# Where the gate weights are split in two: ScalarE and VectorE against GpSimd

## The chip, the cores and the metric

One Trainium2 chip, one of its cores. The time is what the device takes for one launch of the whole program, in microseconds (us). Engines are called by their names or as the profile prints them: PE is TensorE (PEld its weight loads), DVE is VectorE, ACT is ScalarE, POOL is GpSimd, SP is SyncE, which here only starts transfers.

## The reference, cut to what matters

The program is one layer of a diffusion backbone on 512 latent and 256 context tokens, D_MODEL = 2048, all in float32. Four token mixers each give 512 channels (BRANCH_W) per token. The stage that is changed merges them:

```python
h = rms_norm(x, norm_mix) * (1 + sc1) + sh1
..., gates = split_proj(h @ w_in)            # gates: the last 4 * 2048 columns of w_in
def merge(branches, gates_raw, w_branch, w_out):
    g = sigmoid(gates_raw).reshape(b, n, 4, D_MODEL)
    y = g[..., 0, :] * (branches[0] @ w_branch[0])
    for i in range(1, 4):
        y = y + g[..., i, :] * (branches[i] @ w_branch[i])
    return y @ w_out
```

Beside it, in the same stage, runs the rest of the modulation, `silu(c) @ w_ada + b_ada` for 8192 of its columns.

## The kernel before, in words

The stage that matters is called the gate stage here. It makes 64 blocks of 128 gate channels each: block n belongs to branch i = n % 4, and four blocks in a row make one slice of 128 output channels. Its buffers have two halves, and block n uses half k = n % 2.

Every product is made of split numbers. A float32 weight tile is written as a high part in the rounded type fp32r (WHI) and a low part, raw minus high (WLO); the same was done for the activations (HHI, HLO; OTHI, OTLO). A product is then three matmuls of 128x128 by 128x512: high by high, high by low, low by high (L702 to L704).

For block n the work is this, engine by engine, each engine in the order given:

- SP (L416 to L429) loads in pairs of blocks. First the two raw gate tiles, RAW[k], 1 MB each (`w_raw`, L421); each waits for gw_lo, that is, until the tile that stood in that half has been split. Then, for each of the two blocks: b_ada's row (L426) and the branch tile WB[k], 256 KB (L427), once the blocks two earlier have left PE; and the modulation's tile WADA, 1 MB (`w_ada_sb`, L429), which has one buffer only and waits for ada_tap, until VectorE has used up the tile of the block before. All these are in one queue and are issued in this order.
- PE (L750 to L772): 48 matmuls of the gate (after gw_lo), 12 of the branch (after wb_lo), and four short ones that fold the modulation's sum over partitions and add its bias (L770, L771, after ada_tap).
- ScalarE (L1078 to L1098): the high part of the branch tile (L1081), the sigmoid of the gate (L1084), then **the high part of the gate tile of block n + 2** (L1087), then the copy of the modulation row to its stage (L1090) and its transfer out; after every fourth block the transfer of y.
- VectorE (L1410 to L1435): the low part of the branch tile (L1412), the 16 steps of the modulation, one multiply (L1418) and 15 multiply-adds of 128x128 with two tensors of SBUF each (L1421; below they are called taps), gate times branch (L1425, the branch's product from PSUM), the sum y (L1429, L1432), then **the low part of the gate tile of block n + 2** (L1435).
- GpSimd does nothing in this stage.

The 16 taps are chained by a semaphore, each waits for the one before. Both engines' loops have 7 turns of eight blocks and an eighth turn written out, since the last two blocks have no tile n + 2 to split.

The first two gate tiles are loaded when the neighbourhood attention starts. ScalarE makes their high parts at that place, ahead of its part of the attention (L1062 to L1064); VectorE makes their low parts behind it (L1401 to L1403). The engines meet at barriers (`meet`, all four compute engines) before and behind the attention. GpSimd's helper `high` (L1651) makes a high part as raw times one, from two tensors of SBUF; it and the subtraction of L1663 were used by GpSimd for the weights of the neighbourhood attention's own projection.

Of the kernel before, what the change touches and what calls it, by code (L numbers as in the profile page):

```python
# [13 lines left out]
F32 = mybir.dt.float32  # L14
F32R = mybir.dt.float32r
ACT = mybir.ActivationFunctionType
ALU = mybir.AluOpType
# [9 lines left out]
KT = D // P  # L27
# [44 lines left out]
def build_layer(nc, a, out):  # L72

    with ExitStack() as ctx:
        base = (nc.sbuf_base + 63) // 64 * 64

        def at(name, offset, shape, dtype=F32):
            return nc.alloc_sbuf_tensor_at(name, shape, dtype, offset=base + offset)

        def sem(name):  # L80
            return ctx.enter_context(nc.semaphore(name))
# [87 lines left out]
        RAW = at("w_raw", M_HT + 32768, [P, 2, KT, P])  # L169
        WLO = at("w_lo", M_RING + 32768, [P, 2, KT, P], F32R)  # L170
        WHI = at("w_hi", M_RING + 49152, [P, 2, KT, P], F32R)
# [83 lines left out]
        NBLK = 12  # L255
# [12 lines left out]
        def slot_filled(eng, load):  # L268
# [34 lines left out]
        raw_in, ada_in = [sem("raw_in0"), sem("raw_in1")], sem("ada_in")  # L303
        gate_ps, gate_set, br_ps, gated, yt_add, ada_tap, ada_ps, stage_set, w_hi, w_lo, gw_lo, hh_hi, hh_lo = (
            sem(n) for n in ("gate_ps", "gate_set", "br_ps", "gated", "yt_add", "ada_tap", "ada_ps",
                             "stage_set", "w_hi", "w_lo", "gw_lo", "hh_hi", "hh_lo"))
# [58 lines left out]
        def meet(eng, who):  # L365

            k = rounds["n"][who] = rounds["n"].get(who, 0) + 1
            eng.drain().then_inc(arrive, 1)
            eng.wait_ge(arrive, 4 * k)
# [536 lines left out]
        def _(act):  # L906
# [152 lines left out]
                act.wait_ge(proj_done, nav_done(t))  # L1059
                act.copy(NV[:, t, :], PS[:, 2 + t, :]).then_inc(evac[0], 1)  # L1060
            meet(act, "act")
            for k in range(2):  # L1062
                act.wait_ge(raw_in[k], 16 * (NBLK // 2 + 1))
                act.copy(WHI[:, k, :, :], RAW[:, k, :, :]).then_inc(w_hi, 1)  # L1064
            attend(na)
            meet(act, "act")

# [4 lines left out]
                act.sem_inc(y_out[k], 16)  # L1072
            for i in range(NB):
                act.copy(OTHI[:, i, :, :], OT[:, i, :, :]).then_inc(hh_hi, 1)

            def gate_blocks(q, final):
                for b in range(8):
                    n, k = 8 * q + b, b % 2  # L1078
                    act.wait_ge(wb_in[k], 64 * q + 16 * (b // 2 + 1))
                    act.wait_ge(br_ps, n + 1)  # L1080
                    act.copy(WBHI[:, k, :, :], WB[:, k, :, :]).then_inc(wb_hi, 1)  # L1081
                    act.wait_ge(gate_ps, n + 1)
                    act.wait_ge(yt_add, n + 1)
                    act.activation(SG[:, k, :], PS[:, k, :], ACT.Sigmoid).then_inc(gate_set, 1)  # L1084
                    if not (final and b >= 6):
                        act.wait_ge(raw_in[k], 64 * q + 16 * ((b + 2) // 2 + 1 + NBLK // 2))
                        act.copy(WHI[:, k, :, :], RAW[:, k, :, :]).then_inc(w_hi, 1)  # L1087
                    act.wait_ge(ada_ps, n + 1 + 2)
                    act.wait_ge(stage_out[k], 64 * q + 16 * (b // 2 + 1))
                    act.copy(STAGE[0:1, k, :], PS[0:1, 4 + k, 0:P]).then_inc(stage_set, 1)  # L1090
                    act.wait_ge(stage_set, n + 1 + 2)
                    act.dma_start(ada_dram.rearrange("(a n) -> a n", a=1)[:, bass.ds(n * P, P)],
                                  STAGE[0:1, k, :]).then_inc(stage_out[k], 16)
                    if b % 4 == 3:
                        j = b // 4
                        act.wait_ge(yt_add, n + 1 + 2)
                        act.dma_start(y_dram[bass.ds(2 * q + j, 1), :, :].rearrange("a p n -> p (a n)"),
                                      YS[:, j, :]).then_inc(y_out[j], 16)  # L1098

            with act.Fori(0, KT // 2 - 1) as q:  # L1100
                gate_blocks(q, False)
            gate_blocks(KT // 2 - 1, True)
            meet(act, "act")

            def squares(c):
# [61 lines left out]
        def _(dve):  # L1167
            tt, ts, stt = dve.tensor_tensor, dve.tensor_scalar, dve.scalar_tensor_tensor
# [12 lines left out]
            for v in range(2):  # L1181
                dve.wait_ge(ada_col, v + 1)
                b = COL[:, Q_BADA + v * KT:Q_BADA + (v + 1) * KT].unsqueeze(2).to_broadcast([P, KT, 2])
# [13 lines left out]
            for n, gr in enumerate(pieces):  # L1197
                b = gr["b"] + (4 if gr["name"] == "xbc2" else 0)
# [22 lines left out]
            q = Steps(dve, dt_dve)  # L1221
# [176 lines left out]
            dve.sem_inc(ada_tap, 16)  # L1398
            dve.sem_inc(gated, 2)
            dve.sem_inc(yt_add, 2)  # L1400
            for k in range(2):  # L1401
                dve.wait_ge(w_hi, NBLK + 1 + k)
                tt(WLO[:, k, :, :], RAW[:, k, :, :], WHI[:, k, :, :].bitcast(F32), ALU.subtract).then_inc(gw_lo, 1)  # L1403
            for i in range(NB):
                dve.wait_ge(hh_hi, KT + i + 1)
                tt(OTLO[:, i, :, :], OT[:, i, :, :], OTHI[:, i, :, :].bitcast(F32), ALU.subtract).then_inc(hh_lo, 1)

            def gate_blocks(q, final):
                for b in range(8):
                    n, k = 8 * q + b, b % 2  # L1410
                    dve.wait_ge(wb_hi, n + 1)
                    tt(WBLO[:, k, :, :], WB[:, k, :, :], WBHI[:, k, :, :].bitcast(F32), ALU.subtract).then_inc(wb_lo, 1)  # L1412
                    dve.wait_ge(ada_in, 16 * n + 16)
                    dve.wait_ge(ada_ps, n + 1)
                    for c in range(KT):
                        w, col = WADA[:, c, :], CSIL[:, c, 0:1]
                        if c == 0:
                            ts(ADACC[:, k, :], w, col, None, ALU.mult).then_inc(ada_tap, 1)  # L1418
                        else:
                            dve.wait_ge(ada_tap, 16 * n + 16 + c)  # L1420
                            stt(ADACC[:, k, :], w, col, ADACC[:, k, :], ALU.mult, ALU.add).then_inc(ada_tap, 1)  # L1421
                    dve.wait_ge(gate_set, n + 1 + 2)
                    dve.wait_ge(br_ps, n + 1 + 2)
                    y = YS[:, b // 4, :]
                    tt(SG[:, k, :], SG[:, k, :], PS[:, 2 + k, :], ALU.mult).then_inc(gated, 1)  # L1425
                    dve.wait_ge(gated, n + 1 + 2)
                    if b % 4 == 0:
                        dve.wait_ge(y_out[b // 4], 16 * q + 16)
                        dve.tensor_copy(y, SG[:, k, :]).then_inc(yt_add, 1)  # L1429
                    else:  # L1430
                        dve.wait_ge(yt_add, n + 2)
                        tt(y, y, SG[:, k, :], ALU.add).then_inc(yt_add, 1)  # L1432
                    if not (final and b >= 6):
                        dve.wait_ge(w_hi, n + 3 + NBLK)
                        tt(WLO[:, k, :, :], RAW[:, k, :, :], WHI[:, k, :, :].bitcast(F32), ALU.subtract).then_inc(gw_lo, 1)  # L1435

            with dve.Fori(0, KT // 2 - 1) as q:
                gate_blocks(q, False)
            gate_blocks(KT // 2 - 1, True)
            meet(dve, "dve")  # L1440

            def add_projection(c):
# [68 lines left out]
            k = Steps(dve, topk)  # L1511
# [86 lines left out]
        def _(pool):  # L1598
            tt = pool.tensor_tensor
# [14 lines left out]
            n = 0  # L1614
# [36 lines left out]
            def high(w, raw, k, count):  # L1651

                pool.wait_ge(raw_in[k], 16 * count)
                tt(w, raw, ones.unsqueeze(1).to_broadcast([P, KT, P]), ALU.mult).then_inc(w_hi, 1)

            def split(n):

                k = n % 2
                if n >= 2:
                    pool.wait_ge(proj_done, blk_done(n - 2))  # L1660
                high(WHI[:, k, :, :], NRAW[k][:, :, :], k, n // 2 + 1)
                pool.wait_ge(w_hi, n + 1)
                tt(WLO[:, k, :, :], NRAW[k][:, :, :], WHI[:, k, :, :].bitcast(F32), ALU.subtract).then_inc(w_lo, 1)  # L1663
# [11 lines left out]
            def load_bias(h):  # L1675
                for rr in range(2):
                    pool.dma_start(NBIAS[rr * GRID_W:(rr + 1) * GRID_W, h % 2, :, :],
                                   a["rpb_win"][:, h, 1 - rr:16 - rr, :]).then_inc(bias_in, 16)
# [6 lines left out]
            for h in range(HEADS):  # L1685
                if h >= 2:
                    pool.wait_ge(att_raw, NT * (h - 1))
                    load_bias(h)
                    pool.wait_ge(bias_in, 32 * (h + 1))
                tt(NBIAS[:, h % 2, :, :], NBIAS[:, h % 2, :, :],  # L1690
                   CST[:, K_NAM:K_NAM + GRID_W].unsqueeze(1).to_broadcast([P, 15, GRID_W]), ALU.add).then_inc(bias_set, 1)
                if h == 1:
                    for n in range(6, NBLK):
                        split(n)
                    meet(pool, "pool")
            meet(pool, "pool")
            meet(pool, "pool")

            pool.memset(WR[:, :, :], 0.0).then_inc(wr_zero, 1)
# [96 lines left out]
```

## Time and profile before

| | |
|---|---|
| time, median of 3 runs | 3383.14 us (3378.14 to 3383.19) |
| the profiled execution's own time | 3383.14 us |
| its span in the profile | 3381.2 us |
| PE busy | 3005.5 us (89%) |
| DVE busy | 1210.5 us (36%) |
| ACT busy | 504.5 us (15%) |
| POOL busy | 230.1 us (7%), 109 instructions |
| HBM traffic, mean over the span | 202 GB/s |

Busy shares are means over stages that are limited by different things. The gate stage runs from about 1057 us to 2110 us of the span, nearly a third of it. The columns of a window row are the busy time and the count of instructions of each engine, then the clock that TensorE was granted, as a share of full speed, the share of time that the 16 DMA engines were busy, and what they moved in GB/s. A row of the chain of waits gives a start in us from the start of the span, a duration in us, and the work or transfer that everything behind it waited for. A timeline row gives start, duration, engine, line, operation and tiles, and in brackets the idle time ahead of it with what ended that.

### The profile page before, as it was taken

How to read it: one execution, taken by the hardware profiler on the slowest of the kernel's cores; microseconds unless marked ns; L12 is line 12 of the kernel's file. 1: busy time of each engine (PE TensorE's matmuls, PEld its weight loads, DVE VectorE, ACT ScalarE, POOL GpSimd, SP SyncE). 2: the span in 40 equal slices, each digit the busy share in tenths (PEclk: the TensorE clock that was granted, in tenths of full speed). 3: DMA queues.
4: the chain of work that ended last, by engine and by line, in shares of the span. 5: the costliest groups of instructions: out<-in, count | busy, mean ns of one | idle time of the engine just before them, and what ended most of it. 6: DMA issues, size and time to landing. Idle time of an engine off the chain costs nothing.

```text
span 3381.2 us, 31817 instructions
## 1 busy us (share of the span) xinstructions
PE 3005.5 (89%) x12106; PEld 1813.1 (54%) x12106; DVE 1210.5 (36%) x2144; ACT 504.5 (15%) x720; POOL 230.1 (7%) x109
## 2 busy tenths in 40 slices
PE   4699999878977999999999999895999999999996
PEld 3355444447745777777777777783333333333332
DVE  1022034560046565656556565435021121112013
ACT  2100102120023122222212121221000000000001
POOL 0000021345510000000000000001000000000000
PEclk7599999989998999999999999997999999999999
DMA  7911210212112555555555655623799999999996
GB/s 257 327 48 52 81 41 16 80 25 74 52 47 60 148 148 157 137 155 142 150 155 146 155 132 154 241 85 162 308 392 422 406 405 422 405 405 409 418 398 288
DMA packets 447711, 685.09 MB, mean 203 GB/s; under 512 B 8160, under 2 KB 377184, under 8 KB 395808
## 3 DMA queue, kind: packets, MB, share of 16 engines
q1 hardware_dynamic: 441712, 666.74, 56.1%
q0 software_dynamic: 1488, 9.57, 0.8%
q10 hardware_dynamic: 4448, 7.90, 0.6%
q8 instruction: 45, 0.74, 0.1%
q14 instruction: 18, 0.15, 0.0%
HBM read 672.08 MB, written 12.09 MB: 202 GB/s over the span
## 4 chain that ended last, share of the span: by engine, by line
PE 51%; DMA 23%; DVE 18%; issue 3%; ACT 3%; SPq 1%; POOL 1%; DVEq 0%; ACTq 0%; POOLq 0%; PEldq 0%
DVE ada_acc L1421 10%; PE ps L855 9%; DMA w_raw<-in_w_in 8%; PE ps L531 6%; PE ps L885 6%; PE ps L534 6%; DMA w_ada_sb<-in_w_ada 5%; DMA ring<-in_w_up 5%; PE ps L895 3%; PE ps L832 3%; DMA ring<-in_w_ada 2%; PE ps L788 2%; ACT w_hi L1087 2%; PE ps L789 2%; PE ps L790 2%
## 5 line engine op out<-in xcount | busy, mean ns | idle before, releaser
L702 PE MATMUL ps<-h_hi,w_hi 128*128 128x512 f32 x1152 | 475.2, 413 | 13.5 <-POOL w_lo L1663 9.0
L855 PE MATMUL ps<-ring,xs_t 128*64 128x512 f32 x2048 | 447.0, 594 | 32.8 <-DMA ring<-in_w_up 31.6
L703 PE MATMUL ps<-h_lo,w_hi 128*128 128x512 f32 x1152 | 465.2, 404 | 0.0
L704 PE MATMUL ps<-h_hi,w_lo 128*128 128x512 f32 x1152 | 463.0, 402 | 0.0
L1421 DVE SCALAR_TENSOR_TENSOR ada_acc<-w_ada_sb,csil,ada_acc 128x128 f32<-128x128 f32 x960 | 337.9, 352 | 34.1
L855 PEld LDWEIGHTS ps<-ring,xs_t 128*64 128x64 f32 x2048 | 144.5, 137 | 333.7 <-issue 276.1
L702 PEld LDWEIGHTS ps<-h_hi,w_hi 128*128 128x128 f32 x1152 | 226.3, 196 | 72.3 <-POOL w_lo L1663 9.9
L704 PEld LDWEIGHTS ps<-h_hi,w_lo 128*128 128x128 f32 x1152 | 225.8, 196 | 50.3
L703 PEld LDWEIGHTS ps<-h_lo,w_hi 128*128 128x128 f32 x1152 | 226.7, 197 | 46.4
L885 PE MATMUL ps<-ring,hid_t 128*64 128x512 f32 x1024 | 222.8, 593 | 13.2 <-DMA ring<-in_w_down 7.7
L1435 DVE TENSOR_TENSOR w_lo<-w_raw,w_hi 128x2048 fp32r<-128x2048 f32 x62 | 141.9, 2289 | 201.3 <-ACT w_hi L1087 201.3
L1560 DVE TENSOR_TENSOR hid<-hid,ps 128x1024 f32<-128x1024 f32 x8 | 9.8, 1221 | 469.5 <-PE ps L855 469.5
L531 PE MATMUL ps<-hT,ring 128*128 128x512 f32 x384 | 169.5, 600 | 1.4 <-DVE hT L1192 1.4
L534 PE MATMUL ps<-ring,hT 128*128 128x512 f32 x384 | 166.5, 593 | 0.0
L885 PEld LDWEIGHTS ps<-ring,hid_t 128*64 128x64 f32 x1024 | 74.8, 137 | 156.1 <-issue 142.0
L1087 ACT CAST w_hi<-w_raw 128x2048 fp32r<-128x2048 f32 x62 | 118.2, 1906 | 251.1 <-DMA w_raw<-in_w_in 251.1
L895 PE MATMUL ps<-xs,p_gate_t 128*128 128x512 f32 x256 | 116.7, 615 | 20.8 <-DVE xs L1572 20.8
L531 PEld LDWEIGHTS ps<-hT,ring 128*128 128x128 f32 x384 | 73.8, 193 | 90.1 <-issue 87.7
L534 PEld LDWEIGHTS ps<-ring,hT 128*128 128x128 f32 x384 | 72.4, 190 | 88.0 <-issue 87.9
L832 PE MATMUL ps<-h,p_sel 128*128 128x512 f32 x256 | 113.5, 602 | 1.4 <-DVE p_sel L1538 1.4
L788 PE MATMUL ps<-wo_hi,y_hi 128*128 128x512 f32 x256 | 101.3, 396 | 15.1 <-DVE y_lo L1458 13.9
L702 PE MATMUL ps<-o_hi,w_branch_hi 128*128 128x512 f32 x256 | 101.4, 396 | 3.1 <-DVE w_branch_lo L1412 2.9
(337 smaller groups left out, 3204.4 us busy)
## 6 DMA issues: line engine op xcount, KB each, us to landing
ring<-in_w_gate SPq DMA_DIRECT2D x64, 2048.0 KB, 13.0
ring<-in_w_up SPq DMA_DIRECT2D x64, 2048.0 KB, 16.4
ring<-in_w_down SPq DMA_DIRECT2D x64, 2048.0 KB, 25.8
w_raw<-in_w_in SPq DMA_DIRECT2D x64, 1024.0 KB, 9.1
w_ada_sb<-in_w_ada SPq DMA_DIRECT2D x64, 1024.0 KB, 6.0
ring<-in_w_ada SPq DMA_DIRECT2D x16, 2048.0 KB, 17.9
ring<-in_w_in SPq DMA_DIRECT2D x12, 2048.0 KB, 9.4
w_branch_sb<-in_w_branch SPq DMA_DIRECT2D x64, 256.0 KB, 4.8
```

What stands on the lines that cost most here:

```text
L531: mm = pe.matmul(o, w, x, start=k == 0, stop=k == KT - 1)
L534: mm = pe.matmul(o, token_cols(k, gr["t"])[:, 0, :], RING[:, s:s + 2, k, :], start=k == 0, stop=k == KT - 1)
L702: pe.matmul(o, w_hi_, hi, start=start, stop=False)
L703: pe.matmul(o, w_hi_, lo, start=False, stop=False)
L704: return pe.matmul(o, w_lo_, hi, start=False, stop=stop)
L788: pe.matmul(o, hi, OHI[:, n % 2, k, :], start=first, stop=False)
L832: mm = pe.matmul(PS[:, 4 + c, :], PSEL[:, t, :], H2[:, t, c * 512:(c + 1) * 512], start=t == 0, stop=t == NT - 1)
L855: mm = pe.matmul(PS[64 * e:64 * e + 64, 2 * (l // 8) + half, :], XST[:, k, 64 * e:64 * e + 64], w[:, e, kk, half * 512:(half + 1) * 512], ...
L885: mm = pe.matmul(PS[64 * e:64 * e + 64, c, :], HIDT[:, f, 64 * e:64 * e + 64], w[:, e, c * 512:(c + 1) * 512], start=f == 0, stop=f == FF ...
L895: pe.matmul(PS[:, 4 + g % 4, :], PGT[:, t * P:(t + 1) * P], XS[:, c * 512:(c + 1) * 512], start=True, stop=True).then_inc(sc_ps, 1)
L1087: act.copy(WHI[:, k, :, :], RAW[:, k, :, :]).then_inc(w_hi, 1)
L1421: stt(ADACC[:, k, :], w, col, ADACC[:, k, :], ALU.mult, ALU.add).then_inc(ada_tap, 1)
```

## The change

The split of the gate tiles moves to GpSimd as a whole. ScalarE's loop loses the high part (L1087, and L1062 to L1064 ahead of the attention), VectorE's loop loses the low part (L1435, and L1401 to L1403). GpSimd makes the high parts of tiles 0 and 1 at the end of its part of the attention stage, their low parts behind the barrier, and then, in a loop of 31 turns of two blocks, for each n from 2 to 63: wait until PE is through with the branch product of block n - 2 (br_ps), wait for the raw tile, high part, low part. Both other engines' loops become plain loops of eight turns. SP's and PE's programs are unchanged.

```diff
@@ ScalarE
             meet(act, "act")
-            for k in range(2):
-                act.wait_ge(raw_in[k], 16 * (NBLK // 2 + 1))
-                act.copy(WHI[:, k, :, :], RAW[:, k, :, :]).then_inc(w_hi, 1)
             attend(na)
...
                     act.activation(SG[:, k, :], PS[:, k, :], ACT.Sigmoid).then_inc(gate_set, 1)
-                    if not (final and b >= 6):
-                        act.wait_ge(raw_in[k], 64 * q + 16 * ((b + 2) // 2 + 1 + NBLK // 2))
-                        act.copy(WHI[:, k, :, :], RAW[:, k, :, :]).then_inc(w_hi, 1)
@@ VectorE
-            for k in range(2):
-                dve.wait_ge(w_hi, NBLK + 1 + k)
-                tt(WLO[:, k, :, :], RAW[:, k, :, :], WHI[:, k, :, :].bitcast(F32), ALU.subtract).then_inc(gw_lo, 1)
...
                         tt(y, y, SG[:, k, :], ALU.add).then_inc(yt_add, 1)
-                    if not (final and b >= 6):
-                        dve.wait_ge(w_hi, n + 3 + NBLK)
-                        tt(WLO[:, k, :, :], RAW[:, k, :, :], WHI[:, k, :, :].bitcast(F32), ALU.subtract).then_inc(gw_lo, 1)
@@ GpSimd
+            for k in range(2):
+                high(WHI[:, k, :, :], RAW[:, k, :, :], k, NBLK // 2 + 1)
             meet(pool, "pool")
+
+            def low(k, count):
+                pool.wait_ge(w_hi, count)
+                tt(WLO[:, k, :, :], RAW[:, k, :, :], WHI[:, k, :, :].bitcast(F32), ALU.subtract).then_inc(gw_lo, 1)
+
+            for k in range(2):
+                low(k, NBLK + 1 + k)
+            with pool.Fori(1, 32) as q:
+                for k in range(2):
+                    n = 2 * q + k
+                    pool.wait_ge(br_ps, n + 1)
+                    high(WHI[:, k, :, :], RAW[:, k, :, :], k, q + 1 + NBLK // 2)
+                    low(k, n + 1 + NBLK)
```

## Rows read from the trace of the kernel before

**Rows 1.** Windows: 500 us of the gate stage, and 2 us behind an idle stretch.
```profile
1200.00:1700.00 500.00, 470.80 (x1967) 376.50 (x1967) 296.75 (x618) 109.21 (x129) 0.00 (x0) 0.96 0.57 148
2124.00:2126.00 2.00, 2.00 (x6) 1.52 (x5) 1.92 (x1) 0.05 (x1) 0.00 (x0) 0.50 1.05 385
```

**Rows 2.** Waits in 1200:2000: who waited for whom, us in total, times, longest.
```profile
SPq L429 <- DVE ada_acc L1421: 490.9, 49, 11.0
```

**Rows 3.** Waits in 1200:2000, compute engines.
```profile
DVE w_lo L1435 <- ACT w_hi L1087: 152.8, 24, 7.6
...
PE ps L770 <- DVE ada_acc L1421: 49.6, 24, 3.0
```

**Rows 4.** The chain that ended last, from the neighbourhood attention to the last pair.
```profile
974.72 1.90 ACT w_hi L1064
...
1078.26 8.69 DMA w_raw<-in_w_in
...
1701.42 8.32 DMA w_raw<-in_w_in
...
1720.63 6.34 DMA w_ada_sb<-in_w_ada
...
1733.94 8.72 DMA w_raw<-in_w_in
...
2060.25 8.74 DMA w_raw<-in_w_in
```

**Rows 5.** SyncE's queue, two weight loads of the modulation, timeline.
```profile
1688.23 0.55 SPq L429 DMA_DIRECT2D w_ada_sb<-in_w_ada  x1
...
1700.24 0.55 SPq L429 DMA_DIRECT2D w_ada_sb<-in_w_ada  x1
```

**Rows 6.** Groups of instructions in 1080:2060: xcount | busy us, mean ns | idle before.
```profile
L1421 DVE SCALAR_TENSOR_TENSOR ada_acc<-w_ada_sb,csil,ada_acc 128x128 f32<-128x128 f32 x900 | 316.8, 352 | 32.0
...
L1435 DVE TENSOR_TENSOR w_lo<-w_raw,w_hi 128x2048 fp32r<-128x2048 f32 x60 | 137.3, 2289 | 196.6 <-ACT w_hi L1087 196.6
...
L1412 DVE TENSOR_TENSOR w_branch_lo<-w_branch_sb,w_branch_hi 128x512 fp32r<-128x512 f32 x60 | 41.1, 686 | 8.8 <-ACT w_branch_hi L1081 8.6
...
L1081 ACT CAST w_branch_hi<-w_branch_sb 128x512 fp32r<-128x512 f32 x60 | 37.3, 622 | 32.9 <-ACT ada_stage L1090 23.8 <-issue 9.0
```

**Rows 7.** TensorE in order of time, four places of the gate stage.
```profile
1703.55 0.50 PE L702 MATMUL ps<-h_hi,w_hi 128*128 128x512 f32 x1
...
1714.65 0.50 PE L702 MATMUL ps<-o_hi,w_branch_hi 128*128 128x512 f32 x1
...
1721.49 0.50 PE L702 MATMUL ps<-h_hi,w_hi 128*128 128x512 f32 x1
...
2109.31 0.48 PE L771 MATMUL ps<-b_ada_row,cst 1*128 1x128 f32 x2
```

**Rows 8.** TensorE after an idle stretch of 13.9 us, timeline.
```profile
2123.73 0.76 PE L788 MATMUL ps<-wo_hi,y_hi 128*128 128x512 f32 x1 [13.93 <-DVE y_lo L1458]
...
2128.95 0.40 PE L788 MATMUL ps<-wo_hi,y_hi 128*128 128x512 f32 x1
```

**Rows 9.** GpSimd in order of time, beside the grouped-query attention.
```profile
702.19 4.83 POOL L1654 TENSOR_TENSOR w_hi<-na_raw,cst 128x2048 fp32r<-128x2048 f32 x1
...
716.71 4.75 POOL L1663 TENSOR_TENSOR w_lo<-na_raw,w_hi 128x2048 fp32r<-128x2048 f32 x1
```

**Rows 10.** VectorE in the same stretch and just behind it.
```profile
704.40 3.03 DVE L1375 TENSOR_SCALAR pg<-pg,sg 128x768 f32<-128x768 f32 x1
...
722.95 0.62 DVE L1375 TENSOR_SCALAR pg<-pg,sg 128x768 f32<-128x768 f32 x1
```

**Rows 11.** GpSimd and VectorE together, behind the output projection.
```profile
2321.18 4.53 POOL L1704 TENSOR_TENSOR h<-h,shift 128x2048 f32<-128x2048 f32 x1 [4.49 <-DVE h L1473]
2322.22 5.64 DVE L1473 SCALAR_TENSOR_TENSOR h<-x_new,small,scale 128x2048 f32<-128x2048 f32 x1
```

**Rows 12.** VectorE at the start of the neighbourhood attention.
```profile
967.81 0.15 DVE L1368 TENSOR_SCALAR sn<-sn 128x1 f32<-128x1 f32 x1
```

More of the change, by code:

```diff
@@ L1074, in _ @@
                 act.copy(OTHI[:, i, :, :], OT[:, i, :, :]).then_inc(hh_hi, 1)
-            def gate_blocks(q, final):
+            with act.Fori(0, KT // 2) as q:
                 for b in range(8):
@@ L1098, in gate_blocks @@
                                       YS[:, j, :]).then_inc(y_out[j], 16)
-            with act.Fori(0, KT // 2 - 1) as q:
-                gate_blocks(q, False)
-            gate_blocks(KT // 2 - 1, True)
             meet(act, "act")
@@ L1406, in _ @@
                 tt(OTLO[:, i, :, :], OT[:, i, :, :], OTHI[:, i, :, :].bitcast(F32), ALU.subtract).then_inc(hh_lo, 1)
-            def gate_blocks(q, final):
+            with dve.Fori(0, KT // 2) as q:
                 for b in range(8):
@@ L1432, in gate_blocks @@
                         tt(y, y, SG[:, k, :], ALU.add).then_inc(yt_add, 1)
-                    if not (final and b >= 6):
-                        dve.wait_ge(w_hi, n + 3 + NBLK)
-                        tt(WLO[:, k, :, :], RAW[:, k, :, :], WHI[:, k, :, :].bitcast(F32), ALU.subtract).then_inc(gw_lo, 1)
-            with dve.Fori(0, KT // 2 - 1) as q:
-                gate_blocks(q, False)
-            gate_blocks(KT // 2 - 1, True)
             meet(dve, "dve")
```

## The prediction

> **What bounds the kernel now.** I read first the busy table and the slices, then the windows of the gate stage. In 500 us of it PE is busy for 94%, VectorE for 59%, and the DMA engines for 57% at 148 GB/s: nothing is at its limit except, seemingly, PE [rows 1]. But busy durations of matmuls overlap. In order of time, a block's 48 gate matmuls take 1714.65 - 1703.55 = 11.1 us, 0.231 us each [rows 7]; 12 branch matmuls are then 2.8 us, and from the end of the taps to the next gate go 0.86 us (1721.49 against 1720.63, [rows 4, 7]). That is 14.8 us a block, 29.6 us a pair. The pair takes longer: the raw load of the first pair of the loop starts at 1078.26 and that of the last at 2060.25, 30 intervals of 32.73 us [rows 4]. So 3.1 us of a pair are not PE's.
>
> The chain of waits says whose they are: it hardly names PE in this stage. It goes round once per pair through a raw load (8.32 us), both splits, 16 taps, the load of the modulation tile (6.34 us), 16 taps, and the next raw load [rows 4]. VectorE waits in its queue for the high part, 152.8 us in 24 pairs [rows 3], since the low part of tile n + 2 stands ahead of the next block's taps; and SP waits for the taps before it issues WADA, with the next raw loads behind it in its queue [rows 2]. PE then waits for the taps at the end of every second block, 49.6 us in 24 [rows 3].
>
> **What the change takes away.** ScalarE's cast (1.9 us a block) and VectorE's subtraction (2.29 us, [rows 6]) go, and with them the link "raw tile landed, so VectorE may go on to the next taps". If nothing else happened, PE would bound the pair at 29.6 us.
>
> **What it adds.** GpSimd gets two operations a block. It did the same two on the same shapes before: four in a row, high, low, high, low, from 702.19 to 716.71 + 4.75 = 721.46, 19.3 us together [rows 9]. That is 9.6 us in a block of 14.8 us, so GpSimd alone keeps up. The question is what VectorE does meanwhile. Four places show it. While GpSimd ran those four, VectorE's scaling of 128x768 in SBUF took 3.03 us, and 0.62 us as soon as GpSimd was done [rows 10]. Behind the output projection a scalar_tensor_tensor with two SBUF tensors began at 2322.22 while GpSimd ran from 2321.18 to 2325.71, and ended at 2327.86: 2.15 us after GpSimd's end, which is its own length (2048 columns take VectorE 2.29 us, [rows 6]). So it did nothing at all until GpSimd was through [rows 11]. The taps are the same instruction on 128 columns, 0.352 us each [rows 6]. No row shows one of this size beside GpSimd: the bounds are no delay (0) and a wait for the whole GpSimd instruction, and I take the second, as the same form of instruction shows it at 16 times the width.
>
> The Trainium skill ("SBUF — State Buffer", section "SBUF: two separate sides") states it as a rule: VectorE and GpSimd share one pair of ports under an exclusive lock, taken for the whole instruction by whichever starts first, and a VectorE operation with two SBUF inputs needs it. By that rule the taps, the branch's low part and y would all be held; the trace agrees at 2322.22 (5.64 us), and no row shows it for a tap. The sum by this rule is the one below; by the lower bound, no delay, it is that of the first rival.
>
> **The pair after the change, step by step.** Let Z be the end of the taps of an odd block.
> - WADA of the even block is issued, lands, and its taps end: 1688.23 to 1700.24, 12.0 us [rows 5]. GpSimd is idle then. At Z + 12.0 SP issues WADA of the odd block, and 1.2 us later (1701.42 against 1700.24) the raw tiles of the next pair; the first lands after 8.3 us [rows 4], at Z + 21.5.
> - PE meanwhile does 0.9 us of short matmuls, the even gate and its branch. It has idled for over 10 us before (below), and then starts at the lower of its two clocks: behind an idle stretch of 13.9 us the granted clock is 0.50, 1.2 GHz [rows 1], and 12 matmuls take 2128.95 - 2123.73 = 5.2 us instead of 2.8 [rows 8], 2.4 us more. So the branch ends at Z + 0.9 + 13.5 + 2.8 = Z + 17.2. VectorE's gate product and y come behind it, and ScalarE's copy and cast (0.62 us, [rows 6]; some 1.4 us with the waits, an estimate) behind the short matmuls at Z + 18.1; then the branch's low part, 0.69 us. The odd taps start at about Z + 20.2.
> - At Z + 21.5 GpSimd starts. Three of the 16 steps are done. Its four operations take 19.3 us; VectorE gets in one tap at each of the three seams (in rows 9 and 10 it got in one instruction at each). At Z + 40.8 ten are left, 3.9 us at 0.39 each ((316.8 + 32.0) / 900, [rows 6]). The taps end at Z + 44.7.
>
> GpSimd's third operation also waits for PE's odd branch, at Z + 18.1 + 11.1 + 2.8 = Z + 32.0, about when its second ends (Z + 31.2): no more than 1 us. A pair thus takes 44.7 us against 32.73, 12.0 more, and PE, done at Z + 32.0, idles for nearly 13 of them: the stall has changed its cause and grown.
>
> **The sum**, against the profiled execution's own time, 3383.14 us, which is also the median of the runs:
> - 30 intervals by 12.0: +360.
> - The start: two low parts at 4.8 (19.3 / 4) instead of 2.29 us stand beside VectorE's low parts of the four branches, which need the same ports: +5.
> - The end: from the last raw load to the last short matmul it was 2109.8 - 2060.25 = 49.5 us [rows 4, 7]. Now: 31.5 to the end of the odd taps (44.7 - 13.2), then PE's last two blocks, 17.2 + 0.9 + 11.1 + 2.8 + 0.9 = 32.9: 64.4, +15.
> - The start of the neighbourhood attention: ScalarE waited there for two raw tiles and cast them until 974.72 + 1.90 = 976.6 [rows 4], while VectorE had its first maximum ready at 968.0 [rows 12]: -8.6. GpSimd's two high parts now fall into the end of that attention and hold VectorE's scalings there as in [rows 10], 1 to 2 us each: +3.
> - Code: ScalarE's and VectorE's second copies of the loop body fall away; neither stood in a wait, 0.
>
> Sum: 360 + 5 + 15 - 8.6 + 3 = +374; 3757 us.
>
> **Rivals.**
> - Faster: the small taps slip past GpSimd. The point of decision: without the slow clock the odd taps would start at Z + 17.8 and are wanted by Z + 29.6, 5.7 us of slack besides their 6.1. If GpSimd's 19.3 us hold them for less than that, PE bounds the pair at 29.6: 31 pairs by -3.1, and -8.6: 3278 us. Against it stands [rows 11]. The pair is even with before at a hold of 8.8 us, less than two of the four operations.
> - VectorE keeps the ports: its next tap asks 0.04 us after the last (32.0 / 900, [rows 6]), and if it always went first, GpSimd would start at Z + 26 and PE would wait for the low part. The pair would lie between 31.6 (PE with its slow start) and 36 us: some 3345 to 3490 us, near 3400. For it: the taps come densely. Against it: in [rows 9, 10] one VectorE instruction got in per seam.
> - The hold without the slow clock: then PE's even block ends 2.4 us earlier, six more taps are done ahead of GpSimd, and the pair takes 42.2 us: 3757 - 32 x 2.4 = 3680 us.
> - Slower still: GpSimd's loop has counted waits in registers, which it never had before. At 0.5 us for each of its four operations in a pair: +62, 3819 us.
>
> **Chances.** The hold as summed 0.54 (3757), without the slow clock 0.21 (3680), GpSimd's loop dearer 0.10 (3819), VectorE first 0.10 (near 3400), taps untouched 0.05 (3278). The forecast is 3757. The range runs from 3650, below the third rival, to 3825; it leaves out the two cheap cases, 0.15, and little above. What a measurement here can tell from no change is 0.2%, 7 us. Faster: the 0.05 and a third of the VectorE-first case, 0.08; same 0.01; slower 0.91.
>
> **What the changed profile would show.** Right: a raw load every 44 to 45 us; the taps' mean duration far above 0.352 us, since a few of them (four in a pair) last some 4.8 us; GpSimd 4.6 to 4.9 us an operation, busy for about 600 us more; PE waiting for the taps about 12 us a pair, 0.50 of clock behind it; SP's wait for the taps longer. Wrong: taps at 0.352 throughout and a pair below 31 us; or GpSimd operations of 6 us and more, stretched by taps that go first; or PE at full clock behind its wait. The attention should start its softmax about 8 us earlier whatever the rest does. The forecast would be off in size if the raw tile landed much earlier or later than 8.3 us after its issue, since that decides how many taps are still to do when GpSimd takes the ports.

## The result, and the profile after

| | before | after |
|---|---|---|
| time, median | 3383.16 us (3378.14 to 3383.7, 4 runs) | 3706.88 us (3702.98 to 3709.9, 4 runs) |
| span in the profile | 3381.2 us | 3703.7 us |
| PE busy | 3005.5 us (89%) | 3045.2 us (82%) |
| DVE busy | 1210.5 us | 1606.1 us |
| ACT busy | 504.5 us | 391.6 us |
| POOL busy | 230.1 us | 817.8 us |

The ratio is 1.0958 (95% interval 1.0942 to 1.0973): slower by 323.7 us. The forecast was 3757 us, in a range of 3650 to 3825.

VectorE was given less to do and is busy for 396 us more. The groups of the whole run after the change (count, busy us, mean ns) say why:

```profile
L1406 DVE SCALAR_TENSOR_TENSOR ada_acc<-w_ada_sb,csil,ada_acc 128x128 f32<-128x128 f32 x960 | 863.9, 900 | 34.1
...
L1632 POOL TENSOR_TENSOR w_hi<-w_raw,cst 128x2048 fp32r<-128x2048 f32 x64 | 293.9, 4593 | 766.1 <-DMA w_raw<-in_w_in 733.3 <-PE ps L704 32.6
L1680 POOL TENSOR_TENSOR w_lo<-w_raw,w_hi 128x2048 fp32r<-128x2048 f32 x64 | 293.0, 4580 | 43.6 <-ACTq L368 38.8
```

A tap takes 0.900 us on average where it took 0.352 [rows 6], and there are as many. GpSimd's operations take 4.6 us, a little less than the 4.8 of [rows 9]. The windows of the changed kernel, to be read beside [rows 1]:

```profile
1200.00:1700.00 500.00, 372.25 (x1502) 298.13 (x1500) 369.88 (x437) 42.18 (x76) 213.36 (x47) 0.85 0.44 114
1704.00:1706.00 2.00, 0.00 (x0) 0.00 (x0) 1.96 (x2) 0.00 (x0) 1.75 (x1) 0.50 0.00 0
1710.00:1712.00 2.00, 2.00 (x6) 1.58 (x5) 0.69 (x1) 0.62 (x1) 0.00 (x0) 0.50 1.16 328
```

In the same 500 us PE's matmuls fall from 1967 to 1502, and its granted clock from 0.96 to 0.85. Two short windows inside one pair show where that comes from: at 1704 us PE is idle and its clock is at 0.50, 1.2 GHz; at 1710 us it works again and still has 0.50. The same window, from 1 to 3 us behind the end of the wait, shows 0.50 behind each of the 31 long waits for the taps. Who waited for whom in 1200:2300 (us, times, longest; against [rows 3]):

```profile
POOL w_hi L1632 <- DMA w_raw<-in_w_in: 616.2, 26, 24.5
...
PE ps L770 <- DVE ada_acc L1406: 282.5, 25, 11.4
...
POOL w_hi L1632 <- PE ps L704: 27.9, 24, 2.1
```

PE waits for the taps 11.3 us a pair (282.5 / 25), where it was 2.1 (49.6 / 24). VectorE's wait for the high part is gone from the list, as the diff says, and PE never waits there for a low part of GpSimd. GpSimd itself mostly waits, for raw tiles.

SP's queue over one pair, with the first and the last raw load of the loop (start, duration of the issue):

```profile
1074.63 4.84 SPq L421 DMA_DIRECT2D w_raw<-in_w_in  x2
...
1707.86 0.55 SPq L429 DMA_DIRECT2D w_ada_sb<-in_w_ada  x1
...
1719.71 0.55 SPq L429 DMA_DIRECT2D w_ada_sb<-in_w_ada  x1
1720.89 4.60 SPq L421 DMA_DIRECT2D w_raw<-in_w_in  x2
...
1764.14 4.88 SPq L421 DMA_DIRECT2D w_raw<-in_w_in  x2
...
2369.25 4.93 SPq L421 DMA_DIRECT2D w_raw<-in_w_in  x2
```

From 1074.63 to 2369.25 there are 30 intervals of 43.15 us, against 32.73 before [rows 4]. The first of the loads of WADA at 1707.86 is the point called Z in the prediction. The four GpSimd operations of that pair, in order of time (in brackets the idle time ahead of it):

```profile
1729.27 4.64 POOL L1632 TENSOR_TENSOR w_hi<-w_raw,cst 128x2048 fp32r<-128x2048 f32 x1 [23.52 <-DMA w_raw<-in_w_in]
1733.98 4.60 POOL L1680 TENSOR_TENSOR w_lo<-w_raw,w_hi 128x2048 fp32r<-128x2048 f32 x1
1740.05 4.58 POOL L1632 TENSOR_TENSOR w_hi<-w_raw,cst 128x2048 fp32r<-128x2048 f32 x1 [1.46 <-PE ps L704]
1744.71 4.49 POOL L1680 TENSOR_TENSOR w_lo<-w_raw,w_hi 128x2048 fp32r<-128x2048 f32 x1
```

and the chain of waits in the same stretch, the odd block's taps one by one; the ones at 1739.15 and 1739.54 and three between 1749.38 and 1750.93, all 0.36 us, are left out:

```profile
1728.14 0.29 DVE ada_acc L1403
...
1728.46 0.36 DVE ada_acc L1406
...
1728.84 0.36 DVE ada_acc L1406
...
1729.23 4.83 DVE ada_acc L1406
...
1734.09 4.66 DVE ada_acc L1406
...
1738.77 0.36 DVE ada_acc L1406
...
1739.93 0.36 DVE ada_acc L1406
...
1740.31 4.48 DVE ada_acc L1406
...
1744.81 4.55 DVE ada_acc L1406
...
1749.38 0.36 DVE ada_acc L1406
...
1750.93 0.36 DVE ada_acc L1406
```

This is the whole case in eleven lines. Behind the multiply at 1728.14 two taps take 0.36 us. The third is issued at 1729.23, GpSimd's high part starts at 1729.27, and the tap ends at 1734.06, 0.15 us after that does. The next is held for the length of the low part. Then GpSimd waits 1.46 us for PE's branch and four taps run at 0.36 us. The third and fourth operation hold one tap each. The record of the first held tap starts 0.04 us ahead of the operation that holds it, so these start times do not tell which of the two will have to wait. PE, from the end of one odd block's taps to the end of the even branch, and the last instruction of the stage (timeline):

```profile
1707.88 0.80 PE L770 MATMUL ps<-ada_acc,cst 128*128 128x128 f32 x2 [11.29 <-DVE ada_acc L1406]
...
1725.30 0.38 PE L770 MATMUL ps<-ada_acc,cst 128*128 128x128 f32 x2
...
2432.56 0.48 PE L771 MATMUL ps<-b_ada_row,cst 1*128 1x128 f32 x2
```

### The profile page after: what moved, and what is told of

Same layout as the page of the kernel before. It is cut to its first block, busy times and chain, and to the rows that moved or that the text cites. A ratio compares the mean times of both kernels' runs of the same rounds, so it can differ in the third digit from the quotient of the medians.

```text
span 3703.7 us, 32159 instructions
## 1 busy us (share of the span) xinstructions
PE 3045.2 (82%) x12106; PEld 1845.7 (50%) x12106; DVE 1606.1 (43%) x2080; ACT 391.6 (11%) x658; POOL 817.8 (22%) x237
## 4 chain that ended last, share of the span: by engine, by line
PE 62%; DVE 25%; DMA 9%; issue 2%; ACT 2%; POOL 1%; ACTq 0%; SPq 0%; DVEq 0%; POOLq 0%; PEldq 0%
DVE ada_acc L1406 19%; PE ps L855 8%; PE ps L531 6%; PE ps L885 6%; PE ps L702 5%; PE ps L534 5%; PE ps L703 5%; PE ps L704 5%; DMA ring<-in_w_up 5%; PE ps L895 3%; PE ps L832 3%; DMA ring<-in_w_ada 2%; PE ps L788 2%; PE ps L790 2%; PE ps L789 2%
## 5 line engine op out<-in xcount | busy, mean ns | idle before, releaser
L1406 DVE SCALAR_TENSOR_TENSOR ada_acc<-w_ada_sb,csil,ada_acc 128x128 f32<-128x128 f32 x960 | 863.9, 900 | 34.1
L702 PE MATMUL ps<-h_hi,w_hi 128*128 128x512 f32 x1152 | 490.4, 426 | 14.6 <-POOL w_lo L1641 8.5
L703 PE MATMUL ps<-h_lo,w_hi 128*128 128x512 f32 x1152 | 477.3, 414 | 0.0
L704 PE MATMUL ps<-h_hi,w_lo 128*128 128x512 f32 x1152 | 474.4, 412 | 0.0
L1632 POOL TENSOR_TENSOR w_hi<-w_raw,cst 128x2048 fp32r<-128x2048 f32 x64 | 293.9, 4593 | 766.1 <-DMA w_raw<-in_w_in 733.3
L770 PE MATMUL ps<-ada_acc,cst 128*128 128x128 f32 x128 | 37.4, 384 | 354.6 <-DVE ada_acc L1406 354.6
L1680 POOL TENSOR_TENSOR w_lo<-w_raw,w_hi 128x2048 fp32r<-128x2048 f32 x64 | 293.0, 4580 | 43.6 <-ACTq L368 38.8
L702 PEld LDWEIGHTS ps<-h_hi,w_hi 128*128 128x128 f32 x1152 | 234.7, 204 | 77.9 <-issue 13.2
L770 PEld LDWEIGHTS ps<-ada_acc,cst 128*128 128x128 f32 x128 | 27.9, 248 | 370.5 <-DVE ada_acc L1406 364.5
L1410 DVE TENSOR_TENSOR gate<-gate,ps 128x512 f32<-128x512 f32 x64 | 43.8, 684 | 178.1 <-PE ps L704 178.1
L1550 DVE TENSOR_TENSOR xs<-ps,gate_row 128x512 f32<-128x512 f32 x32 | 19.9, 683 | 224.9 <-PE ps L885 224.9
```

The lines of the kernel that those rows point to most:

```text
L702: pe.matmul(o, w_hi_, hi, start=start, stop=False)
L703: pe.matmul(o, w_hi_, lo, start=False, stop=False)
L704: return pe.matmul(o, w_lo_, hi, start=False, stop=stop)
```

## The experiments

All times below are medians; those of the kernel before on the same chip were 3378.2 to 3379.9 us. The pair is the mean distance of the raw loads of SP, as above. Two theories were put against each other. **Port**: GpSimd's operations hold each VectorE instruction that reads two tensors of SBUF, so the taps are late. (These are not the only ones that are held: the scaling of [rows 10] reads one tensor and a column; see e8_memset.) **Latency**: the split simply takes longer on GpSimd (9.2 us a tile, one after the other, behind a wait for the branch), and PE gets its weights late.

**e1_psum_taps**, the changed kernel with the modulation's running sum in PSUM. The multiply writes there too, and now waits for the last tap of the block before; only the last tap writes to SBUF:

```diff
+                    acc = PS[:, 6, k * P:(k + 1) * P]
...
-                            stt(ADACC[:, k, :], w, col, ADACC[:, k, :], ALU.mult, ALU.add).then_inc(ada_tap, 1)
+                            stt(ADACC[:, k, :] if c == KT - 1 else acc, w, col, acc, ALU.mult, ALU.add).then_inc(ada_tap, 1)
```

> The changed kernel, only that the 16 steps of the modulation accumulate in PSUM (the last one writes to SBUF), so that each has one SBUF tensor instead of two; GpSimd's splits and all waits stay. Port theory (GpSimd's operations hold VectorE's instructions with two SBUF tensors): the taps are no longer held, their mean falls from 0.90 us to 0.3 to 0.45 us, the pair falls from 43.2 to about 35 us (y and the branch's low part are still held), 3440 to 3480 us. Latency theory (the split takes 9.2 us on GpSimd instead of 4.2 us and waits for the branch, and PE waits for it): the pair stays near 43 us, about 3700 us.

Measured: 3324.66 us, ratio to before 0.984 (0.9823 to 0.9858), 382 us less than the changed kernel, and 115 us below the forecast of 3440 to 3480; the pair is 30.74 us. Timeline rows of GpSimd and VectorE in one pair:

```profile
1603.10 4.65 POOL L1633 TENSOR_TENSOR w_hi<-w_raw,cst 128x2048 fp32r<-128x2048 f32 x1 [11.22 <-DMA w_raw<-in_w_in]
...
1605.30 0.35 DVE L1407 SCALAR_TENSOR_TENSOR ada_acc<-w_ada_sb,csil,ps 128x128 f32<-128x128 f32 x1
...
1607.83 4.55 POOL L1681 TENSOR_TENSOR w_lo<-w_raw,w_hi 128x2048 fp32r<-128x2048 f32 x1
...
1611.11 1.81 DVE L1418 TENSOR_TENSOR y_sum<-y_sum,gate 128x512 f32<-128x512 f32 x1
```

The tap at 1605.30 takes 0.35 us in the middle of a GpSimd operation that runs from 1603.10 to 1607.75. The sum y at 1611.11, with two tensors of SBUF, starts inside the next one and ends 0.54 us after that operation's end at 1612.38. The groups of VectorE in 1100:2000:

```profile
L1407 DVE SCALAR_TENSOR_TENSOR ps<-w_ada_sb,csil,ps 128x128 f32<-128x128 f32 x818 | 291.2, 356 | 29.2
L1397 DVE TENSOR_TENSOR w_branch_lo<-w_branch_sb,w_branch_hi 128x512 fp32r<-128x512 f32 x59 | 135.5, 2296 | 52.4 <-ACT w_branch_hi L1077 52.4
L1418 DVE TENSOR_TENSOR y_sum<-y_sum,gate 128x512 f32<-128x512 f32 x44 | 67.7, 1539 | 1.5
```

GpSimd was no faster (4.86 us a high part, 4.75 us a low part in that window), and all that was taken away was the taps' second SBUF tensor: what makes the pair 43.15 us is the port. Latency is the smaller limit behind it. With the taps out of the way PE waits for GpSimd's low part, 1.7 us a pair, in the same window:

```profile
PE ps L702 <- POOL w_lo L1681: 49.2, 29, 2.2
```

and the pair is 1.9 us longer than the 28.87 of e2_reorder below, where GpSimd does nothing. The pair came out 4 us shorter than expected, since y (1.54 us) and the branch's low part (2.30 us instead of 0.69) are still held but PE waits for neither.

**e1b_before_psum**, the same edit in the kernel before, as a control.

> Control: the kernel before with the same taps in PSUM, no work on GpSimd. Both theories: only the price of a tap changes. At 0.35 us a tap the time stays at 3383 us; 0.05 us more for each would be 2 x 16 x 0.05 = 1.6 us a pair, 50 us in all.

Measured: 3385.94 us, ratio 1.0016 (1.0006 to 1.0026); a tap in PSUM takes 0.356 us. So PSUM as such gives nothing, and what e1 gained it gained by being out of GpSimd's way.

**e5_double_low**, the changed kernel with each low part made twice:

```diff
+                    pool.wait_ge(w_hi, n + 1 + NBLK)
+                    tt(WLO[:, k, :, :], RAW[:, k, :, :], WHI[:, k, :, :].bitcast(F32), ALU.subtract).then_inc(xw_set, 1)
+                    pool.wait_ge(xw_set, 10 + n - 1)
                     low(k, n + 1 + NBLK)
```

> The changed kernel with each low part made twice in the loop (same values): two more GpSimd operations of 4.6 us a pair. Port theory: each holds one more tap for its whole length, the pair grows from 43.15 by 2 x 4.66 to about 52.5 us, 3980 to 4010 us. Latency theory: the even low part was ready some 14 us before PE wanted it, so the longer split hides and the time stays within 20 us of 3707.

Measured: 3950.74 us, ratio 1.1696 (1.1677 to 1.1716), 29 us below the forecast of 3980 to 4010. The pair is 51.19 us, 8.0 more than the changed kernel's; the mean tap in 1100:2200:

```profile
L1406 DVE SCALAR_TENSOR_TENSOR ada_acc<-w_ada_sb,csil,ada_acc 128x128 f32<-128x128 f32 x647 | 770.4, 1191 | 23.0
```

Latency does not explain this either: PE waits for the taps 19.6 us a pair (352.3 us in 18 waits of 1100:2000). The chain has six held taps in a pair (six of 4.48 to 4.65 us from 1442.40 on) where the changed kernel has four. The dose costs less than the 9.3 us that were forecast, because a tap that is held for 4.66 us would have taken 0.39 us anyway: 2 x (4.66 - 0.39) = 8.5.

**e8_memset**, the changed kernel with two GpSimd operations between the high and the low part that only write:

```diff
+                    for h in range(2):
+                        pool.memset(WLO[:, k, 8 * h:8 * h + 8, :].bitcast(F32), 0.0).then_inc(xw_set, 1)
+                    pool.wait_ge(xw_set, 10 + 2 * n - 2)
                     low(k, n + 1 + NBLK)
```

> The changed kernel with 2 x 1.05 us of memset (into the tile that the low part then overwrites) between each high and low part: GpSimd is busy 4.2 us a pair longer, but these operations only write. If only operations that read SBUF hold the taps: some ten taps run at 0.35 us beside the memsets, the taps end before the last low part, the pair falls to about 40 us, 3590 to 3640 us. If every GpSimd operation on SBUF holds them: the pair grows by 4.4 us, about 3840 us.

Measured: 3535.61 us, ratio 1.0466 (1.0448 to 1.0483): more work on GpSimd, and 171 us less than the changed kernel. The pair is 37.90 us. GpSimd in one pair, timeline:

```profile
1730.28 4.65 POOL L1632 TENSOR_TENSOR w_hi<-w_raw,cst 128x2048 fp32r<-128x2048 f32 x1 [15.31 <-DMA w_raw<-in_w_in]
1734.86 1.84 POOL L1690 MEMSET w_lo<- 128x1024 f32 x2
1736.87 4.50 POOL L1680 TENSOR_TENSOR w_lo<-w_raw,w_hi 128x2048 fp32r<-128x2048 f32 x1 [0.16 <-POOL w_lo L1690]
```

and the chain of waits there:

```profile
1720.57 6.03 DMA w_ada_sb<-in_w_ada
...
1730.43 4.65 DVE ada_acc L1406
...
1735.11 0.36 DVE ada_acc L1406
...
1736.27 0.36 DVE ada_acc L1406
...
1737.64 4.29 DVE y_sum L1417
```

The tap at 1730.43 is held to the end of the high part (1734.93). Then the memsets run from 1734.86 to 1736.70, and four taps run from 1735.11 on at 0.36 us each (the two at 1735.49 and 1735.88 are left out here). Then y is held by the low part for 4.29 us. So a GpSimd operation that reads SBUF holds a VectorE instruction with two SBUF inputs, and one that only writes does not hold it. The Trainium skill ("SBUF — State Buffer", section "SBUF: two separate sides") limits its rule for two-input operations to GpSimd operations that read SBUF; the trace agrees (0.36 us beside the memset, 4.65 us beside the read).

The memset is not harmless to everything. The multiply that opens each block's 16 steps reads one tensor of SBUF and a column and writes to SBUF, and it is held by a memset (timeline):

```profile
1746.30 1.84 POOL L1690 MEMSET w_lo<- 128x1024 f32 x2
1746.82 1.39 DVE L1403 TENSOR_SCALAR ada_acc<-w_ada_sb,csil 128x128 f32<-128x128 f32 x1
```

It takes 0.28 us where GpSimd is idle and ends here at 1748.21, 0.07 us behind the memsets; its mean in 1100:2000 is 0.94 us. In e1_psum_taps, where it writes to PSUM, it took 0.34 us inside a GpSimd operation (at 1617.89).

The time is 54 us below the forecast of 3590 to 3640. The trace shows how the gain feeds itself, though no run isolates it: PE waits for the taps 2.7 us a pair instead of 11.3 (64.1 us in 24 pairs of 1100:2000, and 81.3 us, 3.4 a pair, for GpSimd's low part), its even branch is done earlier, and the odd taps start as soon as WADA lands (6.03 us after 1720.57), not 8.4 us after the issue as in the changed kernel (1728.14 - 1719.71). Ten of 16 steps are then done when GpSimd begins, against three.

**e10_gate_wait**, the changed kernel with GpSimd's wait taken one product earlier:

```diff
-                    pool.wait_ge(br_ps, n + 1)
+                    pool.wait_ge(gate_ps, n - 1)
                     high(WHI[:, k, :, :], RAW[:, k, :, :], k, q + 1 + NBLK // 2)
```

> The changed kernel, but GpSimd's high part waits for the gate product of block n - 2 (gate_ps) instead of the branch product behind it: its third operation of a pair starts up to 1.5 us earlier. Port theory: VectorE used that wait for four taps and now does them behind, so the pair stays within 0.5 us of 43.15, 3690 to 3722 us. Latency theory: the pair is 1.5 us shorter, about 3660 us.

Measured: 3705.46 us, ratio 1.0975 (1.0956 to 1.0993); the pair is 43.17 us, against 43.15. The wait is gone in GpSimd's timeline, where the third operation follows the second at once:

```profile
1734.02 4.61 POOL L1680 TENSOR_TENSOR w_lo<-w_raw,w_hi 128x2048 fp32r<-128x2048 f32 x1
1738.59 4.60 POOL L1632 TENSOR_TENSOR w_hi<-w_raw,cst 128x2048 fp32r<-128x2048 f32 x1
```

and nothing is won: the four taps that ran in the wait run behind instead. The new wait for the branch is not a cause of the loss.

**e2_reorder** asks the other question: was the link between the landing of the raw tile and the odd taps all that PE waited for before? Splits stay on ScalarE and VectorE, but both tiles of a pair are split in the odd block:

```diff
@@ ScalarE, behind the high part of the branch tile
+                    if k and not (final and b >= 6):
+                        act.wait_ge(raw_in[0], 64 * q + 16 * ((b + 1) // 2 + 1 + NBLK // 2))
+                        act.copy(WHI[:, 0, :, :], RAW[:, 0, :, :]).then_inc(w_hi, 1)
...
-                    if not (final and b >= 6):
+                    if k and not (final and b >= 6):
@@ VectorE, behind the taps
+                    if k and not (final and b >= 6):
+                        dve.wait_ge(w_hi, n + 2 + NBLK)
+                        tt(WLO[:, 0, :, :], RAW[:, 0, :, :], WHI[:, 0, :, :].bitcast(F32), ALU.subtract).then_inc(gw_lo, 1)
...
-                    if not (final and b >= 6):
+                    if k and not (final and b >= 6):
```

> The kernel before, splits still on ScalarE and VectorE, but both tiles of a pair are split in the odd block, the even one behind the odd block's taps. Theory (the only stall before was that the odd taps waited behind the split of a raw tile that had not landed): PE bounds the pair at 29.6 us, 31 x -3.1 us, about 3285 us; VectorE waits for no high part for more than 1 us on average. Rival (the queue of loads or the modulation's single buffer is the limit): the pair stays at 32 to 33 us, 3370 to 3390 us.

Measured: 3266.21 us, ratio 0.9669 (0.965 to 0.9689); the pair is 28.87 us. The window that answers to [rows 1]:

```profile
1200.00:1700.00 500.00, 500.00 (x2208) 408.81 (x2207) 334.59 (x692) 125.32 (x145) 0.00 (x0) 1.00 0.65 168
```

PE is busy all 500 us at full clock, with 2208 matmuls instead of 1967. So the aim of the change was sound, only its means was not. The price of 29.6 us for PE's pair was 0.7 us too high. In a block of this run (PE's timeline from 1499.74 on) the gate takes 11.05 us, the branch 2.72 and the short matmuls 0.73, together 14.50, where 11.1, 2.8 and 0.86 had been taken.

**e3_low_only**, as e2_reorder for ScalarE, with all low parts of the gate tiles on GpSimd, half the dose (the loop is shown; the first two tiles stand ahead of it):

```diff
+            with pool.Fori(1, 32) as q:
+                for k in range(2):
+                    low(k, 2 * q + k + 1 + NBLK)
```

> As e2_reorder, but the low parts are GpSimd's and the high parts stay on ScalarE: two GpSimd operations a pair instead of four. Port theory: one operation falls on the odd taps and holds them for 4.6 us less what they had left, the other falls behind them; that is within the slack of 5.7 us, so the pair is 29.6 to 31 us, 3285 to 3330 us, with a tap of about 4.6 us once a pair. Latency theory: PE waits for GpSimd's low part, the pair is above 33 us, over 3390 us.

Measured: 3297.03 us, ratio 0.9749 (0.9729 to 0.9768); the pair is 29.76 us. VectorE's groups in 1100:2000:

```profile
L1421 DVE SCALAR_TENSOR_TENSOR ada_acc<-w_ada_sb,csil,ada_acc 128x128 f32<-128x128 f32 x901 | 445.0, 494 | 32.0
L1432 DVE TENSOR_TENSOR y_sum<-y_sum,gate 128x512 f32<-128x512 f32 x46 | 141.9, 3084 | 1.6
```

The holds are there (a tap is 0.494 us on average, y 3.08 instead of 0.69), and they cost 0.9 us a pair against e2_reorder: they fit into the slack, as the prediction's point of decision says (under 5.7 us on the odd taps). The same instruction on GpSimd is cheap or ruinous by where it falls.

**e7_attn_only**, the kernel before with one part of the change alone, the high parts of tiles 0 and 1 on GpSimd at the end of the attention:

```diff
@@ ScalarE, ahead of attend(na)
-            for k in range(2):
-                act.wait_ge(raw_in[k], 16 * (NBLK // 2 + 1))
-                act.copy(WHI[:, k, :, :], RAW[:, k, :, :]).then_inc(w_hi, 1)
@@ GpSimd, behind the bias of the last head
+            for k in range(2):
+                high(WHI[:, k, :, :], RAW[:, k, :, :], k, NBLK // 2 + 1)
```

> The kernel before with one part of the change alone: the high parts of tiles 0 and 1 are GpSimd's, at the end of the attention. ScalarE no longer waits there for the two raw tiles: 8.5 us less if that part explains the attention's difference, 3370 to 3377 us; 3381 us or more if the three held scalings of VectorE eat it up.

Measured: 3373.95 us against 3378.39, ratio 0.9987 (0.9978 to 0.9996): faster by 4.4 us, with an interval of 1.4 to 7.4. From the issue of the first raw load to ScalarE's first cast behind the attention it is 968.66 to 1054.65, 86.0 us, against 964.49 to 1057.27, 92.8 us, before: 6.8 us less. The 8.5 us of the forecast lie just outside the interval. The 6.8 us are a gain of 9.8, reached 26 us behind the first raw load, less 3.0 for the held scalings.

**e6_both**, e2_reorder and that part together.

> e2_reorder, and the high parts of tiles 0 and 1 made by GpSimd at the end of the attention instead of by ScalarE at its start. The attention showed 8.5 us less in the changed kernel; so 3266 - 8 = 3258 us, 3250 to 3265. If the gain in the attention belonged to something else, 3266 us.

Measured: 3258.62 us, ratio 0.9651 (0.9634 to 0.9667), the fastest of all, 3.5% under the kernel before. Against e2_reorder (0.965 to 0.9689) the intervals overlap, so the step between these two is not shown by itself.

## Why the prediction was right, and where it missed

- **What bounds the kernel: right.** With the queue's link gone and nothing on GpSimd, PE is busy throughout (e2_reorder). The link cost 3.9 us a pair (32.73 - 28.87), not 3.1, since the price of PE's pair, 29.6 us, was 0.7 too high.
- **The hold of the taps: right, and shown.** No row of before had a tap beside GpSimd. The upper bound was taken because of [rows 11], and it was the true one: 4.83, 4.66, 4.48 and 4.55 us for four taps. e1_psum_taps, e5_double_low and e8_memset show the cause. In [rows 10] what was held is another form, with one SBUF tensor and a column; the four places thus show two kinds of hold, which e8_memset tells apart.
- **Up to the start of the odd taps: right to 0.2 us.** From Z = 1707.86: second WADA at + 11.9 (forecast 12.0), raw load at + 13.0 (13.2), even branch ended by 1725.30, + 17.4 (17.2, with PE at 1.2 GHz after its wait), odd taps at 1728.14, + 20.3 (20.2), GpSimd at 1729.27, + 21.4 (21.5).
- **The end of the odd taps: mis-sized.** Forecast + 44.7, measured 1751.3, + 43.4. GpSimd's pass took 19.9 us (to 1749.20) and not 19.3: its operations and seams took 18.5 us, 0.8 less than in [rows 9], and a wait of 1.46 us for the branch came on top (1.2 us on average, 27.9 us in 24), which the prediction saw ("no more than 1 us") but gave no taps to; four ran in it. And it counted the taps let in at the three seams, but not the fourth held tap, which ends with the last operation. Five taps were left instead of ten. That is 1.3 us here, on the mean of all pairs 44.7 - 43.15 = 1.55 us, by 30 intervals 46 us: nearly all of the 50 us between 3757 and 3707. PE accordingly waits 11.3 us a pair and not 12.
- **The start of the stage:** +5 forecast; from ScalarE's first cast behind the attention (1049.90) to the first raw load (1074.63) it is 24.7 us, against 21.0 before: +3.7.
- **The end:** +15 forecast; from the last raw load (2369.25) to 2433.04 it is 63.8 us against 49.5 [rows 4, 7]: +14.3.
- **The attention:** -8.6 + 3 forecast. From the first raw load (965.66) to 1049.90 it is 84.2 us against 92.8: -8.5 in all, where -5.6 was forecast. The skipped wait gave 9.8 us by 26 us behind the raw load, and the holds cost 3.0 of them, as forecast. Another 1.7 us came in the last stretch, 17.28 us from 1032.62 on against 18.94 from 1038.33 on before: the same 34 matmuls kept PE busy for 11.47 and 13.13 us, at a granted clock of 0.80 and 0.73. The prediction had no such term, and in e7_attn_only, which makes the same change there, the clock was 0.73 again; so these 1.7 us are not shown to be the change's. GpSimd's two high parts did hold two of VectorE's scalings, 1.4 us each over the 0.62 us of a free one (timeline; the first row is held by the bias of a head, as in the kernel before, the other two by the high parts):

```profile
998.96 2.55 DVE L1364 TENSOR_SCALAR pn<-pn,sn 128x768 f32<-128x768 f32 x1
...
1004.32 2.00 DVE L1364 TENSOR_SCALAR pn<-pn,sn 128x768 f32<-128x768 f32 x1
...
1009.13 1.99 DVE L1364 TENSOR_SCALAR pn<-pn,sn 128x768 f32<-128x768 f32 x1
```

The profiled runs together: 30 x 10.42 + 3.7 + 14.3 - 8.5, and 1.2 us ahead of the attention, are 323.3; the spans differ by 322.5.

- **The rivals.** "Taps untouched" and "VectorE keeps the ports" are refuted by the chain above: one VectorE instruction per seam, and GpSimd's operations stay at 4.5 to 4.65 us. A GpSimd loop with dearer waits did not come: at most 0.1 us lies between two operations that wait for nothing else. "Without the slow clock" is refuted in its mechanism, as the clock was at 0.50 behind each long wait, though its 3680 us are 27 us off and the forecast 50: its number came nearer by luck.

Not tried: the price of the slow start of PE by itself, since no kernel here keeps PE busy while it waits for the taps.

## What to carry to other kernels

Work moved to an idle GpSimd is free only if the VectorE instructions that it holds are off the path, or have slack for it (e3_low_only). Held here were instructions with two SBUF tensors, and scalings and multiplies from SBUF to SBUF with one tensor and a column. Look in the trace for any place where both engines ran together, and count each GpSimd operation as a stop of its whole length for the instruction that it meets. Before a wait is removed by moving work, try to reorder the queue that holds it: here that gave 3.3%, and the move cost 9.6%.

## What the runs showed of the hardware that was not expected

- A held tap costs hardly more than the operation that holds it: the held taps of the chain end at 1734.06 and 1738.75, 4.69 us apart, beside an operation of 4.60 us; so the hold adds 0.09 us to the operation's length, not the tap's own 0.36.
- GpSimd operations that only write SBUF leave VectorE's two-input instructions at 0.36 us, but hold the multiply with one SBUF tensor and a column (1.39 us instead of 0.28). Lengthening GpSimd's pass by two memsets of 0.92 us each per tile, in which taps can run, made the kernel 171 us faster.
- An operand in PSUM takes a VectorE instruction out of GpSimd's way at no cost of its own (0.356 against 0.352 us for 128 columns).
